# Dealing the dense products of a layer out anew: gate projections beside the attention, mLSTM queries, keys and output gate beside the mLSTM

**Profile.** How to read it: one execution, slowest core, us unless ns; L and a number is a source line. 1 busy time by engine, 2 the same in 40 slices (tenths; PEclk the granted TensorE clock), 3 DMA queues, 4 the chain that set the end, 5 groups by cost and what they waited for, 6 DMA issues and landing times.

```text
span 2794.8 us, 31165 instructions
## 1 busy us (share of the span) xinstructions
PE 2586.5 (93%) x12647; PEld 2093.4 (75%) x12647; DVE 1316.6 (47%) x2512; ACT 1043.4 (37%) x1647; POOL 149.8 (5%) x199
## 2 busy tenths in 40 slices
PE   7997899899999999789989999899999999898887
PEld 6774477788888776357878888788888988686675
DVE  4444556444333443456544434332666664532574
ACT  3324423342331332442333223233555552542462
POOL 1220100000000021010000000000000000001220
PEclk9997899999999999789999999999999999899988
DMA  4223312222322221332232232211000001121001
GB/s 146 79 72 102 125 61 76 91 91 91 104 93 93 84 91 54 120 105 66 76 106 98 95 101 91 80 51 40 17 17 23 31 4 45 54 76 61 31 8 45
DMA packets 103470, 202.11 MB, mean 72 GB/s; under 512 B 7513, under 2 KB 10344, under 8 KB 103200
## 3 DMA queue, kind: packets, MB, share of 16 engines
q1 hardware_dynamic: 100192, 193.09, 21.2%
q0 software_dynamic: 3136, 7.04, 0.9%
HBM read 198.00 MB, written 2.11 MB: 72 GB/s over the span
## 4 chain that ended last, share of the span: by engine, by line
PE 79%; DVE 8%; ACT 8%; issue 3%; POOL 1%; DMA 1%; SPq 0%; DVEq 0%; ACTq 0%; POOLq 0%
PE ps L116 74%; PE ps L119 4%; ACT w_hi L122 2%; DVE w_lo L125 2%; ACT L122 1%; DVE gate_b L125 1%; ACT gla_Kt L122 1%; POOL conv_term L128 0%; DVE prob L134 0%; DMA w_stage<-in_ada_w 0%; POOL gla_Kd L125 0%; ACT gla_decay_bwd L122 0%; DVE ps L134 0%; DVE mixed_lo L125 0%; ACT mixed_hi L122 0%
## 5 line engine op out<-in xcount | busy, mean ns | idle before, releaser
L125 DVE TENSOR_TENSOR w_lo<-w_stage,w_hi 128x2048 fp32r<-128x2048 f32 (+4 forms) x188 | 412.5, 2195 | 650.8 <-ACT w_hi L122 650.8
L122 ACT ACTIVATE w_hi<-w_stage 128x2048 fp32r<-128x2048 f32 (+4 forms) x188 | 343.3, 1827 | 649.1 <-PE ps L116 645.2
L116 PE MATMUL ps<-hx_hi,w_hi 128*128 128x512 f32 (+2 forms) x984 | 396.1, 403 | 2.9 <-DVE w_lo L125 2.9
L116 PE MATMUL ps<-hx_hi,w_lo 128*128 128x512 f32 (+2 forms) x984 | 385.6, 392 | 0.0
L116 PE MATMUL ps<-hx_lo,w_hi 128*128 128x512 f32 (+2 forms) x984 | 385.5, 392 | 0.0
L116 PE MATMUL ps<-w_hi,hx_hi 128*128 128x512 f32 (+1 forms) x576 | 231.7, 402 | 0.0
L116 PE MATMUL ps<-w_hi,hx_lo 128*128 128x512 f32 (+1 forms) x576 | 224.7, 390 | 0.0
L116 PE MATMUL ps<-w_lo,hx_hi 128*128 128x512 f32 (+1 forms) x576 | 224.2, 389 | 0.0
L116 PEld LDWEIGHTS ps<-hx_hi,w_hi 128*128 128x128 f32 (+2 forms) x984 | 184.2, 187 | 50.0 <-issue 7.3
L116 PEld LDWEIGHTS ps<-hx_hi,w_lo 128*128 128x128 f32 (+2 forms) x984 | 183.6, 187 | 42.1
L116 PEld LDWEIGHTS ps<-hx_lo,w_hi 128*128 128x128 f32 (+2 forms) x984 | 184.2, 187 | 41.3 <-issue 2.1
(11 more groups left out here) (375 smaller groups left out, 4445.5 us busy)
## 6 DMA issues: line engine op xcount, KB each, us to landing
w_stage<-in_w_ff SPq DMA_DIRECT2D x64, 1024.0 KB, 5.2
w_stage<-in_w_in SPq DMA_DIRECT2D x44, 1024.0 KB, 5.0
w_stage<-in_ada_w SPq DMA_DIRECT2D x24, 1024.0 KB, 5.1
w_stage<-in_gla_w_in SPq DMA_DIRECT2D x12, 1024.0 KB, 5.1
w_stage<-in_w_out SPq DMA_DIRECT2D x8, 1024.0 KB, 5.3
w_stage<-in_mla_w_in SPq DMA_DIRECT2D x6, 1024.0 KB, 5.1
w_stage<-in_w_proj_att SPq DMA_DIRECT2D x4, 1024.0 KB, 5.1
w_stage<-in_w_proj_mlstm SPq DMA_DIRECT2D x4, 1024.0 KB, 5.0
```

The source lines that it names most:

```text
L116: return Counting() if self.e is None else self.e.matmul(out, a, b, start=start, stop=stop)
L122: return Counting() if self.e is None else self.e.activation(*a, **o)
L125: return Counting() if self.e is None else self.e.tensor_tensor(*a, **o)
```

**Old kernel.**

| | us |
|---|---|
| median of 3 runs (lowest to highest) | 2798.0 (2792.79 to 2801.09) |
| profiled execution, own time | 2796.83 |
| its span in the trace | 2794.8 |
| PE busy | 2586.5 (93%) |
| DVE busy | 1316.6 (47%) |
| ACT busy | 1043.4 (37%) |
| POOL busy | 149.8 (5%) |
| chain that ended last, share of PE | 79% |
| chain that ended last, share of DVE, ACT | 8%, 8% |

**Computes.**

```python
h = rms_norm(x, norm_mix_w)
z = h @ w_in + b_in                       # 5640 columns:
aq, ak, av, mq, mk, mv, mo, mi, mf, ga, gb = split(z)
y_att = dilated_attention(rope(aq), rope(ak), av)          # 8 heads of 64
mq, mk = silu(causal_conv(concat(mq, mk)))                 # 4 taps
y_m = mlstm(mq, mk, mv, mi, mf) * norm_w * sigmoid(mo)     # 4 heads of 128
mixed = sigmoid(ga) * (y_att @ w_proj_att) + sigmoid(gb) * (y_m @ w_proj_mlstm)
x = x + mixed @ w_out
# independent of all this, needed by the later layers:
mod = silu(c) @ ada_w + ada_b             # 2 rows, 3072 columns
```

**Patch.**

- In the plan of weight units, mqk0, mqk1 and mo move behind the modulation, and ga and gb move ahead of them. Beside the attention run mv, mif, the modulation, ga, gb and mqk0, in this order; beside the mLSTM run mqk1, mo and pa.
- mqk0 holds queries and keys of heads 0 and 1, mqk1 those of heads 2 and 3 (before: all queries, all keys). Each of these units is loaded by two DMAs of 256 columns. The SiLU is taken by pairs of heads, and a head waits for its own pair.
- The mLSTM is woven 2 steps to 1 of the projections, after 4 steps of the projections alone. Its decay tiles are made two steps ahead.
- The SBUF layout of the stretch is new; the sigmoids of ga and gb are taken during mo; a row of zeros for the running maximum is replaced by a constant.

```diff
 def layer_plan(self, l):
-        for n, c0 in (("aq", COL_AQ), ("ak", COL_AK), ("av", COL_AV), ("mqk0", COL_MQ), ("mqk1", COL_MQ + 512), ("mv", COL_MV), ("mo", COL_MO)):
+        for n, c0 in (("aq", COL_AQ), ("ak", COL_AK), ("av", COL_AV), ("mv", COL_MV)):
             plan += units(f"{n}.{l}", w["w_in"], c0)
         plan += units(f"mif.{l}", w["w_in"], COL_MI, 8, per=8)
         for g in range(6):
             plan += units(f"ada{l}.{g}", self.ins["ada_w_2"][l], 512 * g)
+        for n, c0 in (("ga", COL_GA), ("gb", COL_GB)):
+            for g in range(2):
+                plan += units(f"{n}{g}.{l}", w["w_in"], c0 + 512 * g)
         for g in range(2):
-            plan += units(f"ga{g}.{l}", w["w_in"], COL_GA + 512 * g)
+            plan += self.beside(units(f"mqk{g}.{l}", w["w_in"], COL_MQ + 256 * g, 256), units(f"mqk{g}.{l}", w["w_in"], COL_MQ + 512 + 256 * g, 256))
+        plan += units(f"mo.{l}", w["w_in"], COL_MO)
+        for g in range(2):
             plan += units(f"pa{g}.{l}", w["w_proj_att"], 512 * g, kn=4)
-        for g in range(2):
-            plan += units(f"gb{g}.{l}", w["w_in"], COL_GB + 512 * g)
...
 # every engine's layer()
         run(woven((self.attention(l), 3), (self.mixer_inputs(l), 2)))
-        run(woven((self.mlstm(l), 1), (self.projections(l), 1)))
+        projections = self.projections(l)
+        for _ in range(4):
+            next(projections)
+        run(woven((self.mlstm(l), 2), (projections, 1)))
...
 # TensorE, mixer_inputs
-        for g in range(2):
-            yield from self.to_features((l, "mqk", g), k.halves(f"mqk{g}.{l}"), [(k.hx, SEQ)], range(4), "conv_in", self.nothing)
-        for name in ("mv", "mo"):
-            yield from self.to_tokens((l, name), k.halves(f"{name}.{l}"), tiles, 512, range(4), "biased", self.nothing)
+        yield from self.to_tokens((l, "mv"), k.halves(f"mv.{l}"), tiles, 512, range(4), "biased", self.nothing)
...
         yield from woven((self.modulation(l), 2), (self.mlstm_gates(l), 1))
+        hx = [(k.hx, SEQ)]
+        for name in ("ga", "gb"):
+            for g in range(2):
+                yield from self.to_features((l, name, g), k.halves(f"{name}{g}.{l}"), hx, range(4), "biased", self.nothing)
+        yield from self.to_features((l, "mqk", 0), k.halves(f"mqk0.{l}"), hx, range(4), "conv_in", self.nothing)
...
 # TensorE, mlstm
-                e.wait_ge(*k.at("silu", l, 1))
+                e.wait_ge(*k.at("silu", l, h // 2))
...
 # TensorE, projections
+        yield from self.to_features((l, "mqk", 1), k.halves(f"mqk1.{l}"), [(k.hx, SEQ)], range(4), "conv_in", self.nothing)
+        yield from self.to_tokens((l, "mo"), k.halves(f"mo.{l}"), [(k.hx, t) for t in range(XT)], 512, range(4), "biased", self.nothing)
         for g in range(2):
-            yield from self.to_features((l, "ga", g), k.halves(f"ga{g}.{l}"), hx, range(4), "biased", self.nothing)
             yield from self.to_features((l, "pa", g), [(f"pa{g}.{l}", 0, 4)], [(k.y_att, SEQ)], range(4), "att_gated", ...)
-        for g in range(2):
-            yield from self.to_features((l, "gb", g), k.halves(f"gb{g}.{l}"), hx, range(4), "biased", self.nothing)
...
 # VectorE, mlstm: decay tiles two steps ahead
+        def decay(h, j):
+            n, w = (XT - j) * P, k.decay[j % 2]
+            ...
+            e.tensor_scalar(w[:, 0:n], k.out["max", l, h][:, j * P:], k.gates[:, 6, 4 * j + h:4 * j + h + 1], None, ALU.add).then_inc(*k.up("vector_step"))
+            ...
         for h in range(MH):
+            decay(h, 0)
+            decay(h, 1)
             yield
             for j in range(XT):
...
                 e.scalar_tensor_tensor(k.pm[:, MLSTM_AT[j]:MLSTM_AT[j] + n], k.out["mlstm", l, h, j], MHD ** -0.5, w[:, 0:n], ...)
+                if j + 2 < XT:
+                    decay(h, j + 2)
                 yield
...
 # ScalarE: SiLU of the queries and keys of two heads; called in the steps of mqk1 and of mo
+    def silu(self, l, g):
+        k, e = self.k, self.e
+        for lo in (2 * g, 2 * g + 4):
+            e.wait_ge(*k.at("conv", l, lo + 1))
+            a = e.activation(k.mqk[:, lo:lo + 2, :], k.mqk[:, lo:lo + 2, :], ACT.Silu)
+        a.then_inc(*k.up("silu", (l, g)))
...
 # GpSimd: the padding columns of the convolution are zeroed, and its taps begin, when the attention has ended
         e.wait_ge(*k.at("y_att_lo", l, XT - 1))
+        for s in k.conv_in:
+            m = e.memset(s[:, 0:CONV - 1], 0.0)
+        m.then_inc(*k.up("conv_zero", (l,)))
```

More of the change, by code:

```diff
@@ L267, in memory @@
         self.mod_cols = place("mod_cols", [P, 2, 16])
-        self.rope_work = place("rope_work", [P, 6, XT, 8])
         self.pos_i = place("positions", [P, XT], I32)
         self.pos_f = place("positions_f", [P, XT])
[L271 to L279, removed]
+        self.junk2_l = place("junk2_l", [P, DM], at=base)
+        self.mv = place("mlstm_v", [P, XT, MH, MHD + 1], at=base)
+        self.mix_a = place("mixed_att", [P, 8, SEQ])
+        self.gbt = place("gate_b", [P, 8, SEQ])
+        self.here = (self.here + 31) // 32 * 32
+        y_at = self.here
+        self.junk_l = place("junk_l", [P, DM])
+        self.diag_l = place("diag_l", [P, 4, P])
+        self.slab = [place(f"row_slab{i}", [P, P]) for i in range(3)]
+        self.rope_work = place("rope_work", [P, 6, XT, 8])
+        self.y_att = split("y_att", [P, 4, SEQ], at=y_at)
         self.gates = place("gates", [P, 8, 16])
         self.mrow = place("running_max_row", [MH, SEQ])
-        self.zrow = place("zero_row", [MH, SEQ])
-        self.rope_tmp = place("rope_swapped", [P, P])
+        self.rope_tmp = self.tiny[:, 128:256]
+        self.bias_row = place("bias_row", [P, 512])
+        self.here = (self.here + 31) // 32 * 32
         att_at = self.here
@@ L296, in memory @@
         self.y_tok = place("y_tok", [P, 512])
[L297 to L302, removed]
+        self.mqk = place("mlstm_qk", [P, 8, SEQ], at=att_at)
+        mo_at = self.here
+        self.mo = place("mlstm_out_gate", [P, XT, 512])
+        self.conv_in = [place(f"conv_in{i}", [P, CONV - 1 + SEQ]) for i in range(2)]
+        self.conv_term = place("conv_term", [P, SEQ])
         self.decay = [place(f"decay{i}", [P, 512]) for i in range(2)]
-        self.here = (self.here + 31) // 32 * 32
-        pm_at = self.here
         self.pm = place("mlstm_prob", [P, 1280])
[L307 to L311, removed]
+        self.nrow = self.bias_row
+        assert self.here <= self.high_end
+        self.y_m = split("y_mlstm", [P, 4, SEQ], at=att_at)
+        self.mixed = Split(place("mixed_hi", [P, 8, SEQ], F32R, y_at), place("mixed_lo", [P, 8, SEQ], F32R, mo_at))
+        self.junk_out = place("out_junk", [P, DM], at=base)
         self.here = base
@@ L434, in units, with beside @@
         if kn <= per:
-            return [(name, v[:, k0:k0 + kn, c0:c0 + n], kn, n)]
-        return [(f"{name}.{i}", v[:, k0 + i * per:k0 + (i + 1) * per, c0:c0 + n], per, n) for i in range(kn // per)]
+            return [(name, [v[:, k0:k0 + kn, c0:c0 + n]], kn, n)]
+        return [(f"{name}.{i}", [v[:, k0 + i * per:k0 + (i + 1) * per, c0:c0 + n]], per, n) for i in range(kn // per)]
+    def beside(self, a, b):
+        return [(name, src + other, k, 2 * n) for (name, src, k, n), (_, other, _, _) in zip(a, b)]
     def layer_plan(self, l):
@@ L528 @@
 MLSTM_AT = (0, 512, 896, 1152)
+MLSTM_TILES = ((0, 1, 4, 5), (2, 3, 6, 7))
 NORM_GROUPS = ((0, 1, 2, 3), (4, 5))
@@ L1356, in mixer_inputs @@
         k, e = self.k, self.e
[L1357 to L1379, removed]
+        product = (l, "mv")
+        heads = lambda a: a.rearrange("p (h d) -> p h d", h=MH)
+        for t in self.steps(k.halves(f"mv.{l}"), XT):
+            if t is not None:
+                e.wait_ge(*k.at("product", product, t))
+                e.wait_ge(*k.at("bias_in", l, "mv"))
+                e.wait_ge(*k.at("ones_set", l))
+                e.tensor_tensor(k.mv[:, t, :, 0:MHD], heads(k.out[product, t]), heads(k.bias_row[:, :]), ALU.add).then_inc(*k.up("biased", (product, t)))
+            yield
         for m in self.steps([(f"mif.{l}", 0, 8)], 1):
@@ L1388, in mixer_inputs, with conv_tiles @@
         yield from woven((self.modulation(l), 2), (self.mlstm_gates(l), 1))
+        for name, dst, first in (("ga", k.mix_a, 0), ("gb", k.gbt, 8)):
+            for g in range(2):
+                product = (l, name, g)
+                for m in self.steps(k.halves(f"{name}{g}.{l}"), 4):
+                    if m is not None:
+                        e.wait_ge(*k.at("product", product, m))
+                        e.tensor_scalar(dst[:, 4 * g + m, :], k.out[product, m], k.col("b_gate", 16 * l + first + 4 * g + m), None,
+                                        ALU.add).then_inc(*k.up("biased", (product, m)))
+                    yield
+        yield from self.conv_tiles(l, 0)
+    def conv_tiles(self, l, g):
+        for j in self.steps(self.k.halves(f"mqk{g}.{l}"), 4):
+            if j:
```

(118 more changed lines are left out.)

53 lines of the change are left out of this document (13 added, 40 removed).

**Forecast.** TensorE was taken to bound nearly every stretch except the attention's second half. Attention going from 243 to 251 us and mLSTM from 139 to 109 gained 22 to 30 us a layer, taken as 25, 50 in all: 2748 us, 8 in 10 between 2708 and 2784.

**After the run.** The kernel now needs 2.5% more time.

| | before | after |
|---|---|---|
| median, us | 2796.64 (4 runs) | 2866.03 (4 runs) |
| lowest to highest, us | 2792.79 to 2801.09 | 2864.71 to 2866.83 |
| after / before, 95% interval | | 1.0247 [1.0229, 1.0265] |
| profiled span, us | 2794.8 | 2863.9 |
| PE busy, us | 2586.5 (93%) | 2600.0 (91%) |

The change costs 69 us: 35 us in layer 0, whose MLP starts at 589.67 us instead of 554.46, and 31 us more up to the MLP of layer 1, which starts at 1514.73 instead of 1448.71. The last 3 us come behind that.

A forecast was written before the change was run, and what follows sets the result against it.

The forecast's parts named there:

- the sum of the forecast: Attention and mLSTM stretches of a layer: 243 + 139 - 251 - 109, a gain of 22 us.
- the 43 us of dense work: mLSTM stretch: it loses 43 us of dense work to the attention stretch, going from 139 us to 96 before added waits.
- the term of 13 us a layer: mLSTM stretch: 13 us added for growing waits, 6.1 us before for the probabilities, making 109 us.
- the modulation beside small attention units: Attention stretch: 12 modulation units near the pace of their loads take 70 us; nearing 60 would raise the gain to 30.
- The attention stretch as a whole: Attention: mv 26, modulation 70, 16 large units 134, rest of mqk0 21, about 251 us against 243.
- TensorE's price of a dense product: All stretches: 0.224 us a matmul, so a dense product of 96 costs 21.5 us wherever it stands.
- the 8.0 to 8.8 that I took: Attention: us for a large unit with two dense steps, set against 6.93 measured for a small one.
- the idle time that I counted beside the modulation: Second half of the attention: 114 us with 62 us of useful TensorE work, so about 52 us idle.
- a way to the other side: mLSTM chain uncovered, with convolution and SiLU at its start: 30 us a layer more, about 2810 us; chance of slower 0.08.

**Why the prediction was wrong.**

I forecast 25 us a layer off. Instead 35 us came on in layer 0 and 31 in layer 1, and the kernel went from 2796.64 to 2866.03 us. Up to the first product behind the mLSTM, layer 0 missed the sum of the forecast by 60 us: 22 us less were worked out, 38 more were measured. Of the 60, 37 lie in the mLSTM stretch and 23 in the attention.

**The main cause.** The forecast took the 43 us of dense work that leave the mLSTM stretch off its length and added 13 us for waits. The stretch did not shrink at all. Up to the first product behind it, it took 135 us before (346 to 481.2 us in layer 0) and 142 after (388 to 519.1, and 11 for the half of mqk1 that now runs ahead). I had seen that two mLSTM steps between dense steps expose a wait, and had sized it by the wait that stood there before, 6.1 us. But those 6.1 us were what was left under a dense step between any two scores. What lay beneath was VectorE's program: the split of the next weight unit, 2.29 us behind ScalarE's 1.89, stands ahead of the probability tile that frees the only bank of scores. Without a dense step over it, TensorE waited for the tile ten times, 29.5 us in all, and 24.5 of these in four waits, one in each head, for a tile behind a split. Moving VectorE's split two dense steps later, with nothing else changed, brought the time from 2866.0 to 2819.8 us: 46 of the 69 us lost. And pairing the mLSTM's steps in the old kernel, a change of one ratio, made it 86 us slower and its waits 29.1 us.

So the step that failed is the term of 13 us a layer for what the mLSTM loses when its dense work is thinned out: 50 us were measured in its place in layer 0 (142 against 135 less 43). Waits of TensorE that the trace names make up 30 of the 50: those for the probability tiles rose from 6.1 to 29.5 us, and those for the normalised values (mlstm_v) from 1.1 to 7.4. The other 20 us go with a lower clock (below) and with what was not taken apart. With both halves of the split moved later, the product behind the mLSTM started 22 us earlier.

The Trainium skill states, in "PSUM — Partial Sum Buffer", section "Engine vs sequencer instructions", that the queues of ScalarE, VectorE and GpSimd are strict FIFO. The trace agrees: a tile whose inputs were there at 392.7 us was made at 396.13, as the split ahead of it (393.92, 2.29 us long) ended.

**The second cause.** The forecast put the modulation beside small attention units at 70 us, near the pace of its loads, and its stretch took 96. Its length hardly goes with the size of the units beside it. Counted from its first matmul to its last step, it took 89 us beside large units in the kernel before, 86 beside small ones in the changed kernel, and 90 beside large ones again when I moved it back. Alone, with no attention beside it, it took 60. So the move won about 3 us there, and it gave up good cover: inside that stretch large units cost little, while beside dense steps each pays for itself. Moving the modulation back to the large units gave 16 us of the 69.

The attention stretch as a whole was forecast at 251 us and took 274 (285 less the 11 of mqk1), against 243 before: the modulation's stretch 26 us longer than taken, the 16 large units 12 shorter, the rest of mqk0 7 and mv 2 longer. So 43 us of dense work went in for 31 us, a gain of 12 us where I had 35. These 31 us and the 7 of the mLSTM stretch are the 38 by which the next product starts later; 3 come back before the MLP. What makes the modulation's stretch 28 us longer beside the attention than alone (96 against 68) was not settled. TensorE is busy for 68.29 us of it instead of 47.32, so most of the difference is time in which TensorE works, on the attention's own matmuls among others; narrowing VectorE's part of the modulation's split took off about 10.

**What held.** TensorE's price of a dense product was right where the engine does not wait: the MLP's stretch of 362 us holds 358.08 us of matmuls before and 358.21 after. It does not hold wherever a product stands, as the paragraph on the clock shows. Large units beside two dense steps cost 7.5 to 8.0 us each, below the 8.0 to 8.8 that I took. Some of the idle time that I counted beside the modulation can be filled: when the products of ga and gb were dealt out between the modulation's units, on top of the later split, the time fell from 2820.3 to 2793.9 us, 13 us a layer. The prediction also named a way to the other side: the mLSTM's chain without its cover, together with the convolution and the SiLU, costs 30 us a layer more, which gives 2810 us. The direction and the place were right, and 0.08 was too low a chance for it. But two thirds of the time lost hung on the order of the split, the convolution cost little, and the modulation's miss, which that way left out, came on top.

**What it was not.** The convolution, which moved beside the mLSTM, cost little: with three of the four taps narrowed to 8 of 512 columns the kernel took 2857.7 us, 8 less. The SiLU was not varied by itself; in the mLSTM stretch of the changed kernel TensorE shows no wait for it.

**The clock.** A lower clock followed on the waits. Dense matmuls of 128 x 512 start every 0.23 us before the wait of 4.06 us and about every 0.43 us behind it. The granted clock is 1.00 from 386 to 391.8 us and 0.50 from 396.7 to 400 us. From the timeline of the changed kernel (start, length):

```profile
390.27 0.40 PE L116 MATMUL ps<-hx_hi,w_lo 128*128 128x512 f32 x1
390.50 0.39 PE L116 MATMUL ps<-hx_hi,w_hi 128*128 128x512 f32 x1
...
398.18 0.63 PE L116 MATMUL ps<-hx_lo,w_hi 128*128 128x512 f32 x1
398.61 0.63 PE L116 MATMUL ps<-hx_hi,w_lo 128*128 128x512 f32 x1
```

The granted clock of the stretch fell from 0.97 to 0.84. The Trainium skill, in "TensorE: Matmul & The Clock Gate", section "What's actually happening", lists two states, 1.2 and 2.4 GHz. The trace agrees: granted clocks of 0.50 and 1.00 are these two levels, and one spacing is nearly twice the other. With the split moved on both engines the clock of the stretch was 0.93, so part of the 46 us may be clock given back; how much was not measured apart.

**What stays open.** After the later split the changed kernel is still 0.8% above the kernel before (ratio 1.0079 [1.0052, 1.0107]), and its mLSTM stretch still loses 28 us in layer 0 where 13 were forecast. Waits of 11.5 us for the tiles, bare pairs of scores and the modulation's place account for some of it; the shares were not taken apart one by one.

**What to carry to other kernels.**

A small wait in a profile is the price of a dependence under its present cover, and not the price of the dependence. Before dense work is taken from beside a serial chain, read each engine's program order: an operation that prefetches for later, such as a weight split, must not stand ahead of the operation that the busiest engine waits for next. When an idle stretch is to be filled, deal independent dense work into it; moving the stretch beside other partners left its length nearly as it was (86 to 90 us).

The version that beats both kernels does that: gates dealt between the modulation's units, one dense step between any two scores, and the split behind the last tile of a head, 2783.5 us, 0.9956 [0.9942, 0.9970] of the kernel before.

**What was not expected of the hardware.**

The same GpSimd instruction varied by a factor of two: one tap of the convolution over 128 x 512 took 3.08 us when VectorE's split of 2.29 us ran beside it (at 394.56 us of the changed kernel), and 1.57 us at the same place when the split had been moved away on VectorE. In that second run the split began at 397.83 us instead, and there GpSimd's next operation, a sum of two tiles, took 3.04 us beside it, where the same operation had taken 1.27 us without it. These are single instructions, and spans on that engine are rough; no experiment was made on it.
